# A chain of ten transformer stages: the last four weight tiles of a stage taken by blocks of tokens, half of the tokens turned inside them, and one ring of weight slots

### Which function is being tuned?

```python
def rmsnorm(x, w):
    xf = x.astype(jnp.float32)
    y = xf * lax.rsqrt(jnp.mean(xf * xf, axis=-1, keepdims=True) + NORM_EPS)
    return (y * w.astype(jnp.float32)).astype(x.dtype)

def swiglu(x, w_gate, w_up, w_down):
    return (jax.nn.silu(x @ w_gate) * (x @ w_up)) @ w_down

# first_block, for each of two layers
f = swiglu(rmsnorm(h, nw[0]), ffn_w_gate[layer, 0], ffn_w_up[layer, 0], ffn_w_down[layer, 0])
h = h + FFN_RES_SCALE * rmsnorm(f, nw[1])
u = rmsnorm(h, nw[2])
...
h = h + rmsnorm(m, nw[3])
f = swiglu(rmsnorm(h, nw[4]), ffn_w_gate[layer, 1], ffn_w_up[layer, 1], ffn_w_down[layer, 1])
h = h + FFN_RES_SCALE * rmsnorm(f, nw[5])
# second_block, for each of two layers: no norm behind the projection
h = rms_norm(x, attn_norm[l])
...
x = x + jnp.concatenate([o_fox, o_diff, o_dsa], axis=-1) @ w_out[l]
h = rms_norm(x, ffn_norm[l])
gate, up = jnp.split(h @ w_gate_up[l], 2, axis=-1)
x = x + (jax.nn.silu(gate) * up) @ w_down[l]
```

### What does the change do?

The last four weight tiles of o1 are used block by block, instead of two. In the middle of block 3's products, TensorE transposes blocks 0 and 1, and ScalarE and VectorE split them; blocks 2 and 3 are turned after the projection. The next stage's first product still waits for the tokens of all four blocks. ScalarE and VectorE go through one block after the other instead of step by step through all four: the square sums of o0 are taken while o1 runs, the norms' scale and epsilon go into the square root, the columns 512 to 1,023 are scaled before the columns 0 to 511, and the addition to `H` without a norm takes o0 as soon as it is there. Raw and split weights share one ring of six slots: the low part is written over the raw tile, and a slot is loaded again when TensorE has used its tile. Splits of the next stage's first tiles lie between the blocks. The diff, cut to its core (whole functions that are new or rewritten are shown as added):

```diff
-RAW = 4
-SPL = 3
+SLOTS = 6
 SLOT = 1024
 AHEAD = 2
-HOLD = 2
+HOLD = 4
...
-        o = t % RAW * SLOT
+        o = t % SLOTS * 2 * SLOT
         return self.W[:, o:o + nk * width]
...
-        return self.WS[:, o:o + nk * width], self.WS[:, o + SLOT:o + SLOT + nk * width]
+        return self.WS[:, o + SLOT:o + SLOT + nk * width], self.WS[:, o:o + nk * width]
...
-        q.wait_ge(f"w_raw{t % RAW}", t)
-        if t >= SPL:
-            q.wait_ge("w_used", t - SPL)
+        q.wait_ge(f"w_raw{t % SLOTS}", t)
...
+def half0_act(q, M, n):
+    if not has_row(M, n):
+        return
+    junk = junk_of(M, n)
+    for m in range(4):
+        q.wait_ge("acc", n, "o0", m)
+        if m >= 2:
+            q.wait_ge("j_sq0", n, m - 2)
+        q.e.activation(junk[m % 2], M.ps("acc", n, "o0", m)[:, :], ACT.Square,
+                       accum_out=M.ss0[:, m:m + 1]).then_inc(*q.up("j_sq0", n, m))
+    q.e.activation(M.wm, M.rp(0, 1), ACT.Sqrt)
...
+def half0_dve(q, M, n):
+    if has_row(M, n):
+        f2 = M.kinds[n]["factor"] ** 2
+        q.wait_ge("j_sq0", n, 3)
+        q.e.tensor_scalar(M.ss0, M.ss0, 1.0 / (D * f2), EPS / f2, ALU.mult, ALU.add).then_inc(*q.up("j_ms", n))
+    else:
+        for m in range(4):
+            hv = M.H[:, m, 0:512]
+            q.wait_ge("acc", n, "o0", m)
+            q.e.tensor_tensor(hv, M.ps("acc", n, "o0", m)[:, :], hv, ALU.add).then_inc(*q.up("j_h0", n, m))
...
+def norm_act(q, M, n, m):
+    if not has_row(M, n):
+        return
+    f2 = M.kinds[n]["factor"] ** 2
+    q.wait_ge("acc", n, "o1", m)
+    q.e.activation(xn_of(M, n)[:, m, 0:512], M.ps("acc", n, "o1", m)[:, :], ACT.Square,
+                   accum_out=M.ss1[:, m:m + 1]).then_inc(*q.up("j_sq1", n, m))
+    q.wait_ge("j_ms", n)
+    q.wait_ge("j_sq1", n, m)
+    q.e.activation(M.rt[:, m:m + 1], M.ss1[:, m:m + 1], ACT.Sqrt, bias=M.ss0[:, m:m + 1],
+                   scale=1.0 / (D * f2)).then_inc(*q.up("j_rt1", n, m))
...
+def norm_dve(q, M, n, m):
+    if n < 0:
+        return
+    if not has_row(M, n):
+        hv = M.H[:, m, 512:D]
+        q.wait_ge("acc", n, "o1", m)
+        q.e.tensor_tensor(hv, M.ps("acc", n, "o1", m)[:, :], hv, ALU.add).then_inc(*q.up("j_h0", n, m, 1,
+                                                                                         also=(("j_h1", n, m),)))
+        return
+    xn = xn_of(M, n)
+    q.wait_ge("j_rt1", n, m)
+    q.e.reciprocal(M.rst[:, 4 + m:5 + m], M.rt[:, m:m + 1]).then_inc(*q.up("j_rs1", n, m))
+    q.wait_ge("j_rs1", n, m)
+    q.wait_ge("row", n)
+    for h in (1, 0):
+        hs = slice(h * 512, (h + 1) * 512)
+        q.e.scalar_tensor_tensor(xn[:, m, hs], M.ps("acc", n, f"o{h}", m)[:, :], M.rst[:, 4 + m:5 + m], M.WR[:, hs],
+                                 ALU.mult, ALU.mult).then_inc(*q.up("j_nb", n, m, h))
+    q.wait_ge("j_nb", n, m, 0)
+    q.e.tensor_tensor(M.H[:, m, 0:512], M.H[:, m, 0:512], xn[:, m, 0:512], ALU.add).then_inc(*q.up("j_h0", n, m))
...
+def join_pool(q, M, n):
+    if not has_row(M, n):
+        return
+    for m in range(4):
+        q.wait_ge("j_nb", n, m, 1)
+        q.e.tensor_tensor(M.H[:, m, 512:D], M.H[:, m, 512:D], xn_of(M, n)[:, m, 512:D],
+                          ALU.add).then_inc(*q.up("j_h1", n, m))
...
+def next_act(q, M, n, m):
+    if n == 9:
+        return
+    xn = xn_of(M, n)
+    if n < 0:
+        q.wait_ge("in")
+    else:
+        q.wait_ge("j_h0", n, m)
+        q.wait_ge("j_h1", n, m)
+        q.wait_ge("acc", n, "o1", m)
+    q.e.activation(xn[:, m, :], M.H[:, m, :], ACT.Square, accum_out=M.ss2[:, m:m + 1]).then_inc(*q.up("j_sq2", n, m))
+    q.wait_ge("j_sq2", n, m)
+    q.e.activation(M.ss2[:, m:m + 1], M.ss2[:, m:m + 1], ACT.Sqrt, bias=M.kc(K_EPS, 1),
+                   scale=1.0 / D).then_inc(*q.up("j_rt2", n, m))
+    q.wait_ge("j_rs2", n, m)
+    q.e.mul(xn[:, m, 0:512], M.H[:, m, 0:512], M.rst[:, m:m + 1]).then_inc(*q.up("j_xa", n, m))
...
+def next_dve(q, M, n, m):
+    if n == 9:
+        return
+    q.wait_ge("j_rt2", n, m)
+    q.e.reciprocal(M.rst[:, m:m + 1], M.ss2[:, m:m + 1]).then_inc(*q.up("j_rs2", n, m))
+    q.wait_ge("j_rs2", n, m)
+    q.e.tensor_scalar(xn_of(M, n)[:, m, 512:D], M.H[:, m, 512:D], M.rst[:, m:m + 1], None,
+                      ALU.mult).then_inc(*q.up("j_xb", n, m))
...
+def turned_pe(q, M, n, h):
+    if n == 9:
+        return
+    bs = [M.take(("j_tp", n, h, b), 4 * h + b, ("j_xl", n, 2 * b + 1, h)) for b in range(4)]
+    for m in (2 * h, 2 * h + 1):
+        for f in range(8):
+            b, old = bs[f // 2]
+            q.wait_ge("j_xb" if f > 3 else "j_xa", n, m)
+            if old:
+                q.wait_ge(*old)
+            c0 = f % 2 * 256 + m % 2 * P
+            mm = q.e.transpose(M.banks[b][:, c0:c0 + P], xn_of(M, n)[:, m, f * P:(f + 1) * P], M.IDN)
+            if m % 2 and f % 2:
+                mm.then_inc(*q.up("j_tp", n, h, f, also=(("j_tp", n, h, f - 1),)))
...
+def turned_act(q, M, n, h):
+    if n == 9:
+        return
+    for f in range(8):
+        q.wait_ge("j_tp", n, h, f)
+        mul = q.e.mul(M.XH[:, f, h * 256:h * 256 + 256], M.ps("j_tp", n, h, f // 2)[:, f % 2 * 256:f % 2 * 256 + 256],
+                      M.cp(C_PRE + (n + 1) * 8 + f))
+        if f % 2:
+            mul.then_inc(*q.up("j_xh", n, f, h, also=(("j_xh", n, f - 1, h),)))
...
+def turned_dve(q, M, n, h):
+    if n == 9:
+        return
+    for f in range(8):
+        xs = slice(h * 256, h * 256 + 256)
+        q.wait_ge("j_xh", n, f, h)
+        q.e.scalar_tensor_tensor(M.XL[:, f, xs], M.ps("j_tp", n, h, f // 2)[:, f % 2 * 256:f % 2 * 256 + 256],
+                                 M.cp(C_PRE + (n + 1) * 8 + f), M.XH[:, f, xs].bitcast(F32), ALU.mult,
+                                 ALU.subtract).then_inc(*q.up("j_xl", n, f, h, also=(("j_xl", n, f),) if h else ()))
...
+def join_act(q, M, n):
+    t = q.tile + (HOLD if n >= 0 else 0)
+    if n >= 0:
+        split_hi(q, M, t)
+    q.tile = t
+    for m in range(4):
+        norm_act(q, M, n, m)
+        if m == 2:
+            turned_act(q, M, n, 0)
+        split_hi(q, M, t + 1 + m if m != 2 else t + 2)
+        next_act(q, M, n, m)
+        split_hi(q, M, t + 1 + m)
+    if n < 9:
+        q.e.activation(M.wm, M.rp(0, 1), ACT.Silu)
+    turned_act(q, M, n, 1)
...
+def join_dve(q, M, n):
+    t = q.tile + (HOLD if n >= 0 else 0)
+    if n >= 0:
+        split_lo(q, M, t)
+    q.tile = t
+    for m in range(4):
+        norm_dve(q, M, n, m)
+        if m == 2:
+            turned_dve(q, M, n, 0)
+        split_lo(q, M, t + 1 + m if m != 2 else t + 2)
+        next_dve(q, M, n, m)
+        split_lo(q, M, t + 1 + m)
+    turned_dve(q, M, n, 1)
...
+def out_bank(h, m):
+    return m // 2 * 4 + h * 2 + m % 2
...
+def out_pe(q, M, n, x, ready):
+    nk, row = M.kinds[n]["nk"], M.kinds[n]["row"]
+    freed = [lambda m, h=h: ("j_nb", n, m, h) if row is not None else (f"j_h{h}", n, m) for h in range(2)]
+    pe_rows(q, M, n, "o0", x, nk, 512, ready, Ring(out_bank(0, m) for m in range(4)), freed[0])
+    bs = [M.take(("acc", n, "o1", m), out_bank(1, m), freed[1](m)) for m in range(4)]
+    def product(m, k, t):
+        b, old = bs[m]
+        bank, ms = M.banks[b][:, :], slice(m * P, (m + 1) * P)
+        wh, wl = M.weights(t)
+        q.wait_ge("w_lo", t)
+        q.wait_ge(*ready(k))
+        if k == 0 and old:
             q.wait_ge(*old)
+        q.e.matmul(bank, x[0][:, k, ms], wh[:, k % 2, :], start=(k == 0), stop=False)
+        q.e.matmul(bank, x[0][:, k, ms], wl[:, k % 2, :], start=False, stop=False)
+        mm = q.e.matmul(bank, x[1][:, k, ms], wh[:, k % 2, :], start=False, stop=(k == nk - 1))
+        used = (("w_used", t),) if m == 3 and k % 2 else ()
+        if k == nk - 1:
+            mm.then_inc(*q.up("acc", n, "o1", m, also=used))
+        elif used:
+            mm.then_inc(*q.up("acc", n, "o1", m, "used", t, also=used))
+    t0 = q.tile
+    q.tile += nk // 2
+    held = nk - 2 * HOLD
+    for k in range(held):
+        for m in range(4):
+            product(m, k, t0 + k // 2)
+    for m in range(4):
+        for k in range(held, nk):
+            if m == 3 and k == held + HOLD:
+                turned_pe(q, M, n, 0)
+            product(m, k, t0 + k // 2)
...
 def out_act(q, M, n):
     nk = M.kinds[n]["nk"]
     feed_rows(feed_act, q, M, nk, 512)
+    half0_act(q, M, n)
+    for _ in range(nk // 2 - HOLD):
+        feed_act(q, M)
     join_act(q, M, n)
...
+def first_cols(q, M, n, x, specs, ring, freed, after=None):
+    turned_pe(q, M, n - 1, 1)
+    for tag, f0 in specs:
+        pe_cols(q, M, n, tag, f0, x, 8, x_ready(n), ring, lambda f, tag=tag: freed(tag, f), after)
...
 def ffn_pe(q, M, n):
     ring = Ring(range(8))
+    first_cols(q, M, n, (M.XH, M.XL), [("g", 0), ("u", 0)], ring, lambda tag, f: ("f_silu" if tag == "g" else "f_mul", n, f))
+    for j in range(2, NJ, 2):
         pe_cols(q, M, n, "g", j, (M.XH, M.XL), 8, x_ready(n), ring, lambda f: ("f_silu", n, f))
```

(117 more changed lines are left out.)

### What did one profiled run look like?

How to read it: one execution, slowest core, us unless ns; L and a number is a source line. 1 busy time by engine, 2 the same in 40 slices (tenths; PEclk the granted TensorE clock), 3 DMA queues, 4 the chain that set the end, 5 groups by cost and what they waited for, 6 DMA issues and landing times.

```text
span 4025.3 us, 44089 instructions
## 1 busy us (share of the span) xinstructions
PE 3745.7 (93%) x18016; PEld 3102.4 (77%) x18016; DVE 1708.2 (42%) x3026; ACT 1361.9 (34%) x2286; POOL 275.6 (7%) x252
## 2 busy tenths in 40 slices
PE   7999998789998999899798998898999998989999
PEld 6887777678887888787677887776788877777887
DVE  3332545443324332653734333666433237653332
ACT  3222433242223222434323222445422234453221
POOL 0000002200000000002700000111000001100000
PEclk9999998989999999999799999997999999899999
DMA  4332220023332333222022332210133222102332
GB/s 133 100 94 89 71 73 1 16 74 100 94 100 79 100 95 99 74 85 63 1 74 79 99 99 77 61 61 1 53 94 100 95 72 57 32 17 84 95 99 84
DMA packets 235976, 299.24 MB, mean 74 GB/s; under 512 B 10240, under 2 KB 180352, under 8 KB 235776
## 3 DMA queue, kind: packets, MB, share of 16 engines
q1 hardware_dynamic: 235632, 295.71, 24.2%
q10 hardware_dynamic: 144, 0.72, 0.1%
HBM read 294.29 MB, written 2.10 MB: 74 GB/s over the span
## 4 chain that ended last, share of the span: by engine, by line
PE 84%; DVE 8%; ACT 5%; issue 2%; POOL 2%; DMA 0%; SPq 0%; ACTq 0%; DVEq 0%; POOLq 0%
PE ps L316 14%; PE ps L318 14%; PE ps L317 14%; PE ps L352 10%; PE ps L354 10%; PE ps L353 10%; PE ps L759 2%; PE ps L724 2%; PE ps L1011 2%; PE ps L745 1%; ACT f_AR L416 1%; POOL f_H L502 1%; DVE f_AR L2198 1%; DVE r_WS L272 1%; DVE r_X L492 1%
## 5 line engine op out<-in xcount | busy, mean ns | idle before, releaser
L272 DVE TENSOR_TENSOR r_WS<-f_W,r_WS 128x1024 fp32r<-128x1024 f32 (+2 forms) x561 | 674.3, 1203 | 1595.6 <-ACT r_WS L263 1594.6
L263 ACT CAST r_WS<-f_W 128x1024 fp32r<-128x1024 f32 (+2 forms) x561 | 576.2, 1028 | 1579.4 <-PE ps L318 806.0
L316 PE MATMUL ps<-r_X,r_WS 128*128 128x512 f32 x2464 | 964.0, 391 | 7.0 <-DVE r_WS L272 6.0
L318 PE MATMUL ps<-r_X,r_WS 128*128 128x512 f32 x2464 | 960.1, 390 | 0.0
L317 PE MATMUL ps<-r_X,r_WS 128*128 128x512 f32 x2464 | 959.6, 389 | 0.0
L316 PEld LDWEIGHTS ps<-r_X,r_WS 128*128 128x128 f32 x2464 | 463.6, 188 | 103.7 <-DVE r_WS L272 6.3
L352 PE MATMUL ps<-r_WS,r_AR 128*128 128x512 f32 x1376 | 535.6, 389 | 3.2 <-DVE r_AR L2351 1.6
L318 PEld LDWEIGHTS ps<-r_X,r_WS 128*128 128x128 f32 x2464 | 463.1, 188 | 96.7
L317 PEld LDWEIGHTS ps<-r_X,r_WS 128*128 128x128 f32 x2464 | 463.7, 188 | 95.3
L354 PE MATMUL ps<-r_WS,r_AR 128*128 128x512 f32 x1376 | 535.3, 389 | 0.0
L353 PE MATMUL ps<-r_WS,r_AR 128*128 128x512 f32 x1376 | 535.3, 389 | 0.0
(11 more groups left out here) (310 smaller groups left out, 3603.9 us busy)
## 6 DMA issues: line engine op xcount, KB each, us to landing
f_W<-in_ffn_w_gate SPq DMA_DIRECT2D x88, 512.0 KB, 3.7
f_W<-in_ffn_w_up SPq DMA_DIRECT2D x88, 512.0 KB, 3.8
f_W<-in_ffn_w_down SPq DMA_DIRECT2D x88, 512.0 KB, 3.6
f_W<-in_w_gate_up SPq DMA_DIRECT2D x88, 512.0 KB, 3.5
f_W<-in_w_down SPq DMA_DIRECT2D x44, 512.0 KB, 3.8
f_W<-in_odd_w_in SPq DMA_DIRECT2D x40, 512.0 KB, 3.8
f_W<-in_even_w_in SPq DMA_DIRECT2D x24, 512.0 KB, 3.7
f_W<-in_w_in SPq DMA_DIRECT2D x20, 512.0 KB, 3.6
```

The costliest lines, as they stand in the source:

```text
L263: q.e.copy(M.split_of(t)[0], M.raw_of(t)).then_inc(*q.up("w_hi", t))
L272: q.e.tensor_tensor(l, M.raw_of(t), h.bitcast(F32), ALU.subtract).then_inc(*q.up("w_lo", t))
L316: q.e.matmul(bank, wh[:, k - k0, js], x[0][:, k, :], start=(k == 0), stop=False)
L318: mm = q.e.matmul(bank, wl[:, k - k0, js], x[0][:, k, :], start=False, stop=(k == nk - 1))
```

### How long did it take before?

| | |
|---|---|
| time, median of 3 runs | 4027.86 us (4026.98 to 4030.89) |
| time of the profiled execution | 4027.49 us |
| span of the profiled execution | 4025.3 us |
| mean granted TensorE clock | 0.951 |
| busy: PE, PEld, DVE, ACT, POOL | 93%, 77%, 42%, 34%, 7% |
| DMA, 16 engines | 24% of the span, 74 GB/s on average |
| chain that ended last | PE 84%, DVE 8%, ACT 5%, issue 2%, POOL 2% |

### What did the forecast say?

The prediction took TensorE to bound the kernel nearly everywhere, with idle time at nine joins. Saving 6 us at six joins and 4 at three was put at 48 us, less about 2 at the start: 3980 us, range 3942 to 4014.

### Faster or slower?

New time over old: 0.9917, so faster.

The changed kernel takes 3995.08 us (median of 4 runs, 3992.84 to 3995.47) against 4027.42 us for the kernel before, a ratio of 0.9917 with the 95% interval 0.9903 to 0.9930: it is faster by about 32 us. The span of the profiled execution is 3993.5 us (4025.3 before), the mean granted clock 0.956 (0.951).

What follows compares the result with a forecast made beforehand.

Steps and rivals of the forecast that it cites:

- Blocks 0 to 2 run their norms under the products, only the last block's chain is exposed: At the joins between stages: blocks 0 to 2 hidden under products; last block's chain, 10.2 us before the change, stays exposed.
- The gap becomes 11.5 us: First join, last product to next stage's first: from 21.5 us to about 11.5, with 2.5 ahead of the last block's chain.
- Scaling the upper columns first hides 1.4 us beside GpSimd's addition: In the last block's chain at a join: about 1.4 us hidden beside GpSimd's addition of 1.45.
- The moved transposes cost 1.8 us a join: The 16 transposes moved into the products before a join cost 1.8 us, at 0.44 for four.
- 2 us are lost because products begin at half clock: Behind a join: products begin earlier, partly at half clock, an estimated 2 us lost.
- The six joins: Joins with two norms: 21.5 - 11.5 - 1.8 - 2, so 6 us saved at each of six.
- The other three joins save 4 us each: The three joins without two norms: 4 us saved at each, estimated from their smaller mean wait.
- The start costs 2 us, since blocks go one by one: At the kernel's start: about 2 us lost because blocks now go one by one.
- The single ring costs nothing: Weight loading through one ring: should cost nothing, since loads fill a quarter of the time.
- Turning half of the tokens inside the products: Inside the products before a join: 16 transposes moved there, counted only as a cost of 1.8 us.
- The way to a slower kernel: Engines fall behind; TensorE stops 4 us inside block 3, waits 18 at the end; joins cost 2 to 3 more: 4050 us.

### Why was the prediction right on the direction and the range, and where its sum was off?

The main cause of the 32 us: four weight tiles instead of two are used block by block at the end of a stage, so the norms of the first blocks start about 18 us before the last product, and the gap in TensorE's products falls, from 21.5 to 12.8 us at the first join. With two tiles and all the rest of the change kept, the kernel took 4050.45 us, 55 us more than with four and 23 more than before the change. The rest of the change with two tiles thus costs 23 us (8 at the start, 15 in the joins), and the four tiles pay 55.

One length explains the joins with two norms: the time from the square behind block 0's last product to the next stage's first product. It is 29.0 to 29.6 us before, 30.3 to 30.9 with four tiles and 30.2 to 30.8 with two. The new order is about 1.2 us longer; four tiles let it start 36 products, 8.2 us, earlier. At the first join 8.2 less 1.3 is 6.9 us, by which the last 264 products of the stage (o1, the upper columns) and the gap behind them became shorter together; products at half clock take 2.1 of it back there, 1.0 on average over the six.

Point by point:

- *Blocks 0 to 2 run their norms under the products, only the last block's chain is exposed.* Half true, and the picture was wrong. They run under the products, but as one chain that from block 0 on is slower than the products: ScalarE and VectorE finish a block before they start the next, a block takes about 6.3 us (its square starts at 381.8, 388.3 and 394.6) where its products take 5.5, and the chain of 30.9 us from block 0's end sets the end of the join. Taking the upper columns' square twice, 0.6 us a block, lengthened each of the six joins' gaps by 2.3 to 2.5 us, that is by all four blocks, and left the three joins that have no such square alone. The kernel before had less of this work behind its last product, 21.5 us, since block 0's first norm and addition were done by then; but in its code every block's second norm waits for the last product of o1, so four tiles with its order could have brought the first norms alone under the products.
- *The gap becomes 11.5 us: 10.2 less 1.4 for the last block's chain, and 2.5 for what stands ahead of it.* The last block's chain took 8.0 us from its first scaling to the next product (404.67 to 412.69), better than the 8.8 of the sum. What stands ahead was mis-sized: 4.8 us from the end of the last product (399.9) to that scaling, since the turn of 3.1 us, the end of block 2's norm and a weight split lie in front of it. The gap is 12.8.
- *Scaling the upper columns first hides 1.4 us beside GpSimd's addition.* It hides about 1.1: from the first scaling to the square behind the addition it takes 2.7 us (404.67 to 407.35) instead of 3.7, and beside GpSimd VectorE's own addition takes 1.22 us instead of 0.69. The other 1.1 us that the last block's chain lost lie behind that square (5.3 us instead of 6.5).
- *The moved transposes cost 1.8 us a join.* Measured: 1.8, in eight of nine.
- *2 us are lost because products begin at half clock.* The first 100 products behind the join took 0.7 to 2.4 us more in five of the six joins with two norms, and 1.9 less in the sixth: 1.0 on average. The mechanism was right. The six joins saved 5.7 us each, where the prediction said 6; that they are so close is partly luck, for the gap shrank by 8.6 us on average instead of 10, and half clock cost 1.0 instead of 2.
- *The other three joins save 4 us each.* They saved 1.1, 5.2 and 0.0. The gap shrank by 3.7 to 5.1, and 1.8 us of transposes and, in the two joins behind a mix, 0.9 and 1.9 us of half clock took it back. The prediction took 4 us from a mean of the waits without putting these two costs against it.
- *The start costs 2 us, since blocks go one by one.* It cost 7.6, and most of it for another reason: a weight split stands ahead of the first norm and waits for its weights until 13.8 us, and the turn lies between the norms. With no split ahead of a norm at the start and the halves turned behind the norms, the one run's span fell by 5.3 us; the first product then came 2.9 us later than before the change, which is the part that the prediction had put at 2. Less these 2 the terms of the prediction sum to 46 us, not the 48 that its 3980 us stands for. The start (5.6 us more than was put down) and the three joins (5.7 us less saved) make up most of the distance from there to the measured 32.
- *The single ring costs nothing.* Right as far as the trace tells: the stages between the joins changed by 1.1 us in all, and by 0.0 in most. The ring was not tried alone.
- *Turning half of the tokens inside the products* was put down as a plain move of 1.8 us. With the turn moved behind the products the kernel took 3998.66 us against 3995.08: the place is worth little, since the turn lies in the chain of ScalarE and VectorE in both.
- *The way to a slower kernel: ScalarE and VectorE fall behind, TensorE stops 4 us at the turn inside block 3 and still waits at the end, 4050 us.* They did fall behind, 6.3 us a block against 5.5, but not far enough with four tiles: the 16 transposes of the turn ran through without a stop. With two tiles TensorE stopped there for 2.1 and 2.8 us at the first join, and the kernel took the 4050 us.

How much an order by steps through all blocks, together with four tiles, would give, was not tried; nor was the new order with two tiles and the turn behind the products.

### What carries over to other kernels?

When work at a stage's end is taken under the products block by block, compare the time that the side engines need for one block, end to end, with the time of its products: where it is longer (6.3 against 5.5 us here), the whole chain of all blocks sets the end, and an operation added to it counted in full here, even in the first block. Look where the chain of waits leaves TensorE, not where TensorE stops. A helper that is shared by all joins also runs at the start, where its order can wait for data that a later join has long had.

### What did the runs show of the hardware?

VectorE's addition of two operands in SBUF took longer beside GpSimd's: 1.22 us instead of 0.69. The line of the kernel before, where it ran alone, then those of the changed kernel, where GpSimd's addition (L460) ran beside it (duration ns min/median/max):

```profile
L469 DVE TENSOR_TENSOR f_H<-f_H,f_X x20: 691/692/693, 386.9 to 2514.4; 128x512 f32<-128x512 f32 x20
```

```profile
L452 DVE TENSOR_TENSOR f_H<-f_H,f_AR x24: 1199/1224/1300, 384.6 to 2494.6; 128x512 f32<-128x512 f32 x24
...
L460 POOL TENSOR_TENSOR f_H<-f_H,f_AR x24: 1266/1289/1301, 384.0 to 2494.0; 128x512 f32<-128x512 f32 x24
```

At the first join GpSimd added from 384.02 to 385.32 and VectorE from 384.56 to 385.86: VectorE ended 0.54 us after GpSimd, as if it had mostly waited, and it did so by 0.54 to 0.55 us all 24 times. The Trainium skill, "SBUF — State Buffer", section "SBUF: two separate sides", says that a VectorE operation with two inputs in SBUF and a GpSimd operation that reads SBUF take a shared pair of ports as an exclusive lock, so that the later one blocks. The trace agrees in the main: the addition took 0.53 us more than alone. It does not agree fully: an addition of 0.69 us that had waited until GpSimd's end would end 0.69 us after it, not 0.55. This addition lies on the chain in every block of the first join.
